# A lead of ten query pieces, x in four chunks between them, squares in two parts and a reordered final norm, in an eight-core hybrid layer kernel

**Profiler page.** The page is one execution under the profiler, slowest core; times in us unless marked ns, Lnnn a source line. Parts: engine busy times, 40 slices in busy tenths (PEclk is TensorE's granted clock), DMA queues, the critical chain, the costliest instruction groups (busy, mean ns, idle before and its releaser), DMA issues.

```text
span 782.5 us, 9651 instructions; the slowest of 8 cores (768.9 to 782.5 us)
## 1 busy us (share of the span) xinstructions
PE 729.5 (93%) x3654; PEld 494.8 (63%) x3654; DVE 596.3 (76%) x680; ACT 517.7 (66%) x612; POOL 20.6 (3%) x35
## 2 busy tenths in 40 slices
PE   4899989999998999999989999999999999998993
PEld 2876867676665767776546565776686655554541
DVE  3528656687989787688878797879677898978774
ACT  3575767766666675585678686776675867657662
POOL 3000000000000000010000000000000010000000
PEclk9999999989999999999998999999999999999996
DMA  9956499999999888889999999799899988999994
GB/s 237 249 155 176 89 272 276 280 287 280 279 286 288 277 284 274 294 295 285 342 319 295 321 305 354 231 302 340 227 316 326 306 261 287 307 324 339 319 324 150
DMA packets 62026, 218.30 MB, mean 279 GB/s; under 512 B 7047, under 2 KB 7303, under 8 KB 61908
## 3 DMA queue, kind: packets, MB, share of 16 engines
q1 hardware_dynamic: 60312, 213.62, 87.8%
q0 software_dynamic: 1296, 3.47, 1.4%
q10 hardware_dynamic: 372, 0.59, 0.3%
HBM read 214.68 MB, written 2.98 MB: 278 GB/s over the span
## 4 chain that ended last, share of the span: by engine, by line
PE 66%; DMA 18%; DVE 8%; ACT 4%; issue 2%; SPq 1%; DVEq 0%; ACTq 0%
PE bank L619 42%; DMA raw<-w_all 12%; PE bank L560 10%; DVE low L1221 5%; PE bank L643 4%; DMA raw<-w_q_k 4%; ACT high L815 3%; PE bank L525 2%; DMA final_g<-final_g 2%; DVE decay L1259 1%; PE bank L452 1%; PE bank L678 1%; PE bank L717 1%; PE bank L722 1%; DMA own_rows<-x_ext 1%
## 5 line engine op out<-in xcount | busy, mean ns | idle before, releaser
L1221 DVE TENSOR_TENSOR low<-raw,high 128x1024 fp32r<-128x1024 f32 x392 | 469.1, 1225 | 144.4 <-ACT high L815 139.9
L815 ACT ACTIVATE high<-raw 128x1024 fp32r<-128x1024 f32 x392 | 406.4, 1059 | 176.2 <-DMA raw<-w_all 141.0
L619 PE MATMUL bank<-low,x_hi 128*72 128x512 f32 (+1 forms) x448 | 144.4, 404 | 7.4 <-DVE low L1221 6.3
L619 PE MATMUL bank<-high,x_hi 128*72 128x512 f32 (+1 forms) x448 | 144.1, 404 | 4.8 <-ACT high L815 4.8
L619 PE MATMUL bank<-high,x_lo 128*72 128x512 f32 (+1 forms) x448 | 143.0, 401 | 0.0
L619 PEld LDWEIGHTS bank<-low,x_hi 128*72 128x72 f32 (+1 forms) x448 | 63.2, 146 | 55.7 <-DVE low L1221 20.3
L619 PEld LDWEIGHTS bank<-high,x_lo 128*72 128x72 f32 (+1 forms) x448 | 65.3, 146 | 41.1
L619 PEld LDWEIGHTS bank<-high,x_hi 128*72 128x72 f32 (+1 forms) x448 | 63.3, 146 | 43.2 <-ACT high L815 7.1
L560 PE MATMUL bank<-all_hi,high 128*128 128x260 f32 x256 | 54.2, 294 | 5.6 <-ACT high L815 5.6
L560 PE MATMUL bank<-all_lo,high 128*128 128x260 f32 x256 | 53.1, 290 | 0.0
L560 PEld LDWEIGHTS bank<-all_hi,high 128*128 128x128 f32 x256 | 42.3, 198 | 8.7 <-ACT high L815 7.5
(11 more groups left out here) (256 smaller groups left out, 730.1 us busy)
## 6 DMA issues: line engine op xcount, KB each, us to landing
raw<-w_all SPq DMA_DIRECT2D x352, 512.0 KB, 8.1
raw<-w_q_k SPq DMA_DIRECT2D x32, 512.0 KB, 8.2
h_rows<-x_rows SPq DMA_DIRECT2D x4, 1024.0 KB, 16.3
raw<-x_ah SPq DMA_DIRECT2D x8, 512.0 KB, 9.0
state<-s POOLq DMA_DIRECT2D x4, 512.0 KB, 8.8
state_s<-state SPq DMA_DIRECT2D x4, 512.0 KB, 15.4
final_g<-final_g SPq DMA_DIRECT2D x1, 576.0 KB
own_rows<-x_rows SPq DMA_DIRECT2D x4, 128.0 KB
```

Of the source, the lines that this page charges most:

```text
L619: mm = MM(bank[0:rows, 2 * PAIR[name] + n, :], lhs, (hi, lo)[wp][:, n * HW:(n + 1) * HW], start=(k == 0 and a == 0), stop=(k == KT - 1 and ...
L815: A(high[s % HIS][:, :], raw[s // 2 % SLOTS][:, s % 2, :], ACT.Copy).then_inc(hi_ready, 1)
L1221: V.tensor_tensor(low[s // 2 % SLOTS][:, s % 2, :], raw[s // 2 % SLOTS][:, s % 2, :], high[s % HIS][:, :].bitcast(F32), ALU.subtract).then ...
```

**Timings so far.**

| what | us |
|---|---|
| median of 3 runs | 789.77 (787.35 to 791.3) |
| the profiled execution | 784.24 |
| its span on the slowest core, 6 | 782.5 |
| spans of all cores | 768.9 to 782.5 |
| PE busy on core 6 | 729.5 (93%) |
| DVE, ACT, POOL busy | 596.3, 517.7, 20.6 |
| moved by DMA | 218.30 MB, 279 GB/s over the span |

**Task.**

```python
h = rmsnorm(x, norm_g)
ga, gb, cB, cC, cx, cg, q, k, v, gg, lr = split(h @ w_in)
u = cC * cx;  za = cB * causal_conv3(u) * silu(cg);  branch_a = za @ w_branch_a
alpha = sigmoid(lr @ w_alpha2 + b_alpha) ** (1/16)      # lr: 16 columns, the "code"
S_t = diag(alpha_t) S_{t-1} + k_t^T v_t;  o_t = q_t S_t
branch_b = (headnorm(o) * silu(gg)) @ w_branch_b
x = x + (sigmoid(ga) * branch_a + sigmoid(gb) * branch_b) @ w_out
y = rmsnorm(x, final_norm_g)       # also returned: the conv rows and S of each sequence
```

**Modification.** It orders the head of the program anew, and the end. The list `PIECES` now begins with q0 to q9, k0, q10, k1, q11, q12, k2, k3, q13, q14, q15, k4; eleven k pieces, not ten, follow among the groups. All k tiles use banks 6 and 7. Own rows come in two DMAs from SP and `x_ext` in one from ACT. The four chunks of `h_rows` are issued ahead of pieces 3, 5, 7 and 8, turned ahead of pieces 3, 5, 7 and 9, and the code of each chunk is made behind the next chunk's turn, the last ahead of k0 (piece 10). `square(0)` and `square(1)` come behind ACT's piece 10, the other two and the root behind piece 11. The loads of w2 wait for ACT's fifth piece. TensorE runs 17 matmuls of constants around the turn of the own rows (`spin`; their results are not used). At the end `final_g` is issued ahead of `x_res`, GpSimd multiplies the first half by it, DVE the third quarter; the last quarter is multiplied and scaled in one instruction; the mean's last sum is folded into ACT's root.

```diff
-K_AT = (4, 12, 22, 32, 44, 58, 76, 88, 99, 108)
+K_AT = (6, 15, 24, 33, 43, 54, 66, 78, 89, 99, 108)
-UNITS = [("q", 0), ("k", 0), ("k", 1), ("q", 1), ("q", 2), ("q", 3), ("k", 2)] + [("q", n) for n in range(4, HK)]
-PIECES = [(kind, 2 * n + half) for kind, n in UNITS for half in range(2)]
+PIECES = [("q", k) for k in range(10)] + [("k", 0), ("q", 10), ("k", 1), ("q", 11), ("q", 12), ("k", 2), ("k", 3)]
+PIECES += [("q", k) for k in range(13, KT)] + [("k", 4)]
...
-        TURN_BANKS = (2, 3, 4, 5, 6, 7, 2, 3) + (2, 3) * 4
+        TURN_BANKS = (4, 5, 6, 7) * 4
-        AT_CODE, AT_SCALES, AT_SPREAD, AT_STACK = 5, 7, 9, 10
+        AT_CODE, AT_SCALES, AT_SPREAD, AT_STACK = 10, 12, 13, 15
-        AT_SOFT, AT_LOGS, AT_SUMS, AT_EXPS = (tuple(COVER[2 * n:2 * n + 2]) for n in range(4))
+        AT_SOFT, AT_LOGS, AT_SUMS, AT_EXPS = (tuple(COVER[n:n + 2]) for n in (0, 2, 4, 7))
+        SPIN_FIRST, SPIN_HALF, SPIN_WEIGHTS = 6, 3, 8
...
             pool.wait_ge(piece_done, END["v1"] + 1)
...
+            pool.wait_ge(fin_in, 16)
+            pool.wait_ge(y_sum, 2)
+            nc.gpsimd.tensor_tensor(m_row[:, 0:W], y_row[:, 0:W], final_g[:, 0:W], ALU.mult).then_inc(y_weighted, 1)
...
+            def spin(n, b):
+                for _ in range(n):
+                    MM(bank[0:2 * RANK, b, 0:P], ones_32[:, :], diag[:, 0, :], start=True, stop=True)
...
             for s in range(NPIECE):
+                for q in range(4):
+                    if s == 2 * q + 3:
+                        for k in range(CH * q, CH * (q + 1)):
+                            turn_others(k)
+                        if q:
+                            code(q - 1)
                 if s == AT_CODE:
-                    code()
+                    code(3)
...
             act.wait_ge(y_mean, 1)
-            A(stat[0:NR, T_MISC + 1:T_MISC + 2], stat[0:NR, T_MISC:T_MISC + 1], ACT.Sqrt).then_inc(y_root, 1)
+            act.wait_ge(y_sq, 4)
+            A(stat[0:NR, T_MISC + 1:T_MISC + 2], stat[0:NR, T_YSQ + 3:T_YSQ + 4], ACT.Sqrt,
+              bias=stat[0:NR, T_MISC + 4:T_MISC + 5], scale=1.0 / D).then_inc(y_root, 1)
             act.wait_ge(y_rstd, 1)
+            act.wait_ge(y_weighted, 1)
```

More of the change, by code:

```diff
@@ L70 @@
     for half in range(2):
-        PIECES += [("k", 6 + m) for m in range(len(K_AT)) if K_AT[m] == 2 * at_unit + half]
+        PIECES += [("k", 5 + m) for m in range(len(K_AT)) if K_AT[m] == 2 * at_unit + half]
         PIECES.append((name, 2 * n + half))
@@ L390, in _ @@
             pool.dma_start(lr_w[:, :, :], w_lr_d.rearrange("p (k r) -> p k r", k=KT)).then_inc(lr_in, 16)
-            for n in range(6):
-                pool.dma_start(w2[n * RANK:(n + 1) * RANK, :], w2_d).then_inc(w2_in, 16)
             pool.wait_ge(own_lo, 4)
@@ L396, in _ @@
             nc.gpsimd.tensor_copy(all_lo[:, :, 0:NR], x_lo[:, :, 0:NR].bitcast(F32)).then_inc(own_copied, 1)
+            pool.wait_ge(hi_ready, 5)
+            for n in range(6):
+                pool.dma_start(w2[n * RANK:(n + 1) * RANK, :], w2_d).then_inc(w2_in, 16)
             pool.wait_ge(logits, NJ)
@@ L472, in turn_others @@
                 tr.then_inc(oth_turned, 1)
+            pe.wait_ge(eps_set, 1)
+            spin(SPIN_FIRST, 7)
             pe.wait_ge(ident_in, 16)
+            pe.wait_ge(ext_in, 16)
             for q in range(4):
                 turn_own(q)
+                if q == 1:
+                    spin(SPIN_HALF, 7)
+            spin(SPIN_WEIGHTS, 7)
             def spread_rows():
@@ L552, in k_piece @@
                         k = half * KT // 2 + i
-                        if j == 0 and wp == 0:
-                            pe.wait_ge(oth_lo_set, max(k, 5) + 1 if half == 0 else k + 1)
                         for xp in range(2 - wp):
@@ L1509, in _ @@
                 if s == 1:
-                    for k in range(KT // 2):
-                        oth_lows(k)
-                if s == 3:
                     dve.wait_ge(lr_whi, 1)
@@ L1515, in _ @@
                                     ).then_inc(lr_wlo, 1)
-                    for k in range(KT // 2, KT):
-                        oth_lows(k)
+                for q in range(4):
+                    if s == 2 * q + 2:
+                        for k in range(CH * q, CH * (q + 1)):
+                            oth_lows(k)
                 if s == AT_SCALES:
@@ L1572, in _ @@
                         make_p(half)
-                    if half and s == COVER[6]:
+                    if half and s == COVER[7]:
                         for n in range(5):
@@ L1619, in _ @@
             dve.sem_inc(y_rstd, 1)
-            V.tensor_scalar(m_row[:, W:D], m_row[:, W:D], one, None, ALU.mult).then_inc(y_done, 1)
+            V.tensor_scalar(m_row[:, W:W + HW], m_row[:, W:W + HW], one, None, ALU.mult)
+            V.scalar_tensor_tensor(out=m_row[:, W + HW:D], in0=y_row[:, W + HW:D], scalar=one, in1=final_g[:, W + HW:D],
+                                   op0=ALU.mult, op1=ALU.mult).then_inc(y_done, 1)
 def _layout(c):
```

138 lines of the change are left out of this document (67 added, 71 removed).

**Effect.** Faster: a run takes 0.81% less time than it did.

The changed kernel took 783.92 us (median of 22 runs, 779.80 to 832.41), the kernel before, on the same chip in turn, 789.91 us (22 runs, 787.32 to 833.93). The ratio is 0.9919, 95% interval 0.9895 to 0.9943: faster, by 6.0 us of medians against 5.2 forecast. In some executions of any kernel the cores of one half of the chip are granted a lower clock and the time is longer: medians here are over all executions, ratios leave those out. The profiled execution took 783.46 us, its slowest core, 7, a span of 781.7.

The account below looks back on a forecast made before the run. From 18 us TensorE is busy nearly without a break; in the head it and the DMA take turns. Head 0, middle 2.5, end 2.7: 5.2 us off, median 789.77 to 784.6; range 778 to 791, the forecast's own 781 to 788.

Parts of the forecast that it names:

- The end: From the last weights on: 3.7 us gained less 1.0 for GpSimd's multiplication, 2.7 gained (3.7 gained to 0.6 lost).
- The refinement and the scalings keep their length: Behind the root: ScalarE's half the same instruction, VectorE's two halves as long as its one, or 0.1 us less.
- The collision: At the end: GpSimd's multiplication, taken as 2.1 us, holds VectorE's `stat` sum; residual's second part 1.1 us late, 1.0 taken.
- never 0: At the end: by the port rule, GpSimd's multiplication costs VectorE 1.1 or 2.1 us by order of arrival, never 0.
- The head: Up to the groups: q8 lands at 39.5, k0 starts at 49.5, groups at 95.3; 0.1 us gained (5.5 to 2.6 lost).
- The head loses its cover: Rival, chance 0.13: q8 lands by old rates, k0 at 52, 2.6 us lost, middle's idle time stays; 789.8, no change.
- the 53 that was to count as wrong: Sign in the head: k0 starting later than 53 us shows the prediction wrong; 47 to 52 shows it right.
- The rival of the low clock: Rival in the head, chance 0.14: over ten us of TensorE's work at half clock; k0 at 65, 800 us, slower.
- the signs of being wrong: Half clock between 12 and 45 us; k0 after 53; `low` waits over 5 us; VectorE idle over 2 before the residual.
- The middle: Groups to 328 us: of 7.95 us TensorE idle time, 2.5 gained, with 0 and 6.8 as bounds.
- late k weights: In the middle: TensorE's 2.1 us of waits for `high` at k pieces, counted as gone.
- VectorE's long steps at the cover pieces are the cause and remain: In the middle: cause of the 4.7 us of waits behind `low`; shorter runs between k pieces give 0.4.

Follow-up runs that it names:

- the end alone: Kernel before with only the change's new end; head, list and k pieces as before: 806.37 us, ratio 1.0041 to the kernel before.
- the head alone: Changed kernel with the end of the kernel before: 805.79 us, ratio 0.9975 to the kernel before.
- the early sum: Changed kernel with VectorE's two-column sum one piece earlier, its `final_g` wait behind the residual: 803.18 us, ratio 0.9990; repeated on another chip, 804.36 us.
- the third chip: Changed kernel unaltered, against the kernel before, on a chip granted about 0.99 on most cores: 789.35 us against 801.42, ratio 0.9909.

**Why the prediction was right and wrong.**

**The total** came within 0.7 us of the measured median, on terms of which two were off by 1.5 and 1.0 us and made up for each other: 0.2 + 4.0 + 1.7 = 5.9 us in place of 0 + 2.5 + 2.7. So the closeness is luck in part, and the 5.9 leaves out the 2.6 us that the profile lost behind the last k piece.

**The end, forecast 2.7, measured 1.74: the failed step is "The refinement and the scalings keep their length".** With it everything behind the root was put at no change; it became 0.85 us longer. Of this 0.21 are in the refinement and the scalings, and 0.64 in the transfer of the output, for which the sum has no term. The table has the terms from the last `high` on, as means. Its forecast is that for core 6, where 771.47 and 1.1 us make 6.17 us behind the last `high` at 766.40, and before it was 7.39.

| | before | after | change | forecast (core 6) |
|---|---|---|---|---|
| to the end of the last residual sum | 7.44 | 6.14 | -1.30 | -1.22 |
| from there to the root | 2.17 | 0.88 | -1.29 | -1.39 |
| to ScalarE's scaling | 1.11 | 1.27 | +0.16 | 0 |
| to the issue of the last half of `y` | 1.18 | 1.23 | +0.05 | 0 |
| to the end of the span | 4.26 | 4.90 | +0.64 | 0 |

VectorE used to scale its half in 0.75 us, and its `y` left 0.35 us ahead of ScalarE's. Now it needs 0.48 and 0.74, and both halves leave within 0.04 us of each other; the last then lands 0.64 us later behind its issue. The 0.64 us come with the new end: the end alone has 4.91 us there, the head alone 4.25. That the joint start is the cause of the slower landing is argued from these rows, not shown: no kernel staggered the halves with the new end.

The collision was forecast well, for partly wrong reasons. The order was right: `low` at once, the multiplication behind it (768.87 to 771.63 on core 7, when the forecast run is shifted by the later last `high`, 769.4 to 771.5), the `stat` sum held. It is longer than taken, 2.34 to 3.21 us for 2.1: where no `low` runs as it begins, 2.34 to 2.38, and where it begins within one, it ends 2.2 to 2.3 us behind that `low`. It cost 1.1 to 1.6 us at the residual: with the early sum the last residual sum ends 4.45, 4.57 and 4.93 us behind the last `high` (means of three executions, which have no wait for `final_g` there either), and 6.05 on a core with the sum held. But TensorE's last matmuls were 0.40 us each, and these rows of before, core 6, show 0.63 behind an idle time of 2.89, TensorE first, then the scaling and the two halves of `y`:

```profile
771.08 0.70 PE L619 MATMUL bank<-low,m_hi 128*72 128x512 f32 x1 [2.89 <-DVE low L1221]
...
772.43 0.63 PE L619 MATMUL bank<-low,m_hi 128*72 128x512 f32 x1
...
777.12 0.75 DVE L1620 TENSOR_SCALAR m_row<-m_row,stat 72x1024 f32<-72x1024 f32 x1
777.90 0.33 SPq L382 DMA_DIRECT2D y<-m_row  x1
...
778.25 0.58 ACTq L1116 DMA_DIRECT2D y<-m_row  x1
```

The granted clock was 0.50 there, from 772 to 774 us, and is 1.00 in after from 769 to 771: TensorE no longer idles so long ahead of its last work. The forecast had carried the slow matmuls over. By the Trainium skill (SBUF — State Buffer, SBUF: two separate sides) whichever of the two starts first has the ports for its whole instruction, and the other waits. The trace agrees with that in either order: behind GpSimd the sum takes 2.32 us and a `low` of 1.23 takes 3.35; where VectorE comes first it pays nothing, and it is GpSimd's product that waits for the end of the `low`, as above. The prediction's "never 0" left this second order out, which 34 of 72 cores show.

**The head, forecast 0.1 gained, measured 0.21: right in its sum, with two errors in it.** q8 landed at 42.36 on core 7, not 39.5, and k0 began at 52.0 in the mean, 54.2 on core 7, past the 53 that was to count as wrong. That is the first half of the rival *The head loses its cover*, q8 at 42.0 and k0 at 52; only its price came back, behind k0. The rate was not the cause: by the stretches above 11.4 MB had moved by then, some 1.06 more than the 10.36 that were counted ahead of q8; which transfers those were isn't shown. Against that, from k0 to the groups it took 43.6 us and not 45.8: k1 waited 0.6 us (forecast 1.5), and the remainder for spread, stack and logits was smaller. The rival of the low clock, to which the forecast gave 0.14, was half there: on core 7 the granted clock fell at both places above, one of the signs of being wrong, but for 3.4 us at a time, and not for the ten us of work that the rival needs; the clock lost in the head is 2.9 us in the mean, before 1.5. It may be part of why k0 is late.

**The middle, forecast 2.5, measured 4.0: neither of its two terms came as written.** The forecast was 2.1 us of late k weights, counted as gone, and 0.4 of the 4.7 behind `low`. As means over the cores the waits for k weights are 1.0 us before and 1.1 after, so they did not go; on core 6 of before they stood at 2.1. The waits for `low` fell from 4.0 to 0.8. So "VectorE's long steps at the cover pieces are the cause and remain" failed: it laid all four waits of core 6 to the decay. Two of them stand behind its steps, 1.67 and 0.50 us, and on core 7 of after they remain, 1.25 and 0.52. The other two, 1.74 and 0.82, stand behind `u_row` and `sig_row`, which VectorE makes from the results of groups. `u_row` runs there at 243.35 us, while the k pieces around it end at 227.5 and begin at 257.0. Before, core 6, VectorE and TensorE:

```profile
243.35 1.22 DVE L1361 TENSOR_TENSOR u_row<-bank,cx_row 74x1024 f32<-74x1024 f32 x1 [0.31 <-PE bank L619]
...
246.00 0.68 PE L619 MATMUL bank<-low,x_hi 128*72 128x512 f32 x2 [1.74 <-DVE low L1221]
```

and after, core 7, where TensorE is in a k piece from 233.82 to 239.7 us:

```profile
235.18 1.21 DVE L1380 TENSOR_TENSOR u_row<-bank,cx_row 74x1024 f32<-74x1024 f32 x1
```

A k piece now covers `u_row`, and no wait follows it. (`sig_row` has no k piece beside it in after either; why its wait is gone isn't shown.) With the old places, on core 6 of the kernel with six k pieces in the head, the same wait is back:

```profile
239.81 0.69 PE L628 MATMUL bank<-low,x_hi 128*72 128x512 f32 x2 [1.74 <-DVE low L1240]
```

Over the cores of the first pair the waits behind `u_row` and `sig_row` go from 2.2 us to none, those behind the decay's steps from 1.8 to 0.7. On the third chip the change has none behind the former and 1.6 behind the latter.

**"Behind 328 us nothing changes" missed in this profile**, +2.59 us in the mean. TensorE's idle time there is 16.5 and 17.0 us, the same; the clock lost is 5.6 and 7.6 us, on cores 4 to 7 alone (11.1 to 14.4, the others below 1). That it belongs to the change isn't shown: the medians and the full-clock cores of the third chip give 6.0 and 6.2, which fits the sum without it.

**What to carry to other kernels.**

A better order is worth what its engines wait: count TensorE's idle time in the stretch, look at what the late engine did just before each wait, and ask whether TensorE would still wait at the clock that the chip grants. A short operation with two SBUF inputs on VectorE doesn't belong behind the start of a GpSimd operation; one piece earlier it costs 0.15 us. And what leaves last, the output's transfers, is a term of its own: two halves that leave together landed later here than two that leave one behind the other, though the cause wasn't isolated.

**What the hardware showed unexpectedly.**

GpSimd's product of two 72x1024 tensors took 2.34 to 2.38 us, and up to 3.21 where it began within a `low` of VectorE. Behind it a VectorE sum over one column lasted 2.32 us and a `low` 3.35, but the residual, with one input in PSUM, ran beside it at its usual 0.69. Two loads of 288 KB in rows of 2304 bytes took the core's rate from 326 and 418 to 104 and 172 GB/s. One chip granted four of its cores about 0.88 in nearly every run, and there a change worth 6 to 9 us elsewhere was worth 0.4, with an error of 1.3.
